# Decay exponents of the Mamba-2 scan: one 96-row matmul for four heads, one exponential per unit

### What is the reference?

```python
def ssd_scan(x, dt, a, bmat, cmat):
    ...
    xdt = (x * dt[..., None]).reshape(b, c, L, g, r, p)
    da = jnp.moveaxis((dt * a).reshape(b, c, L, g, r), 2, -1)
    a_cs = jnp.cumsum(da, axis=-1)
    ...
    seg = a_cs[..., :, None] - a_cs[..., None, :]
    lower = jnp.tril(jnp.ones((L, L), dtype=bool))
    decay_in = jnp.exp(jnp.where(lower, seg, -jnp.inf))
    cb = jnp.einsum('bclgn,bcsgn->bcgls', cm, bm)
    y_diag = jnp.einsum('bcgls,bcgrls,bcsgrp->bclgrp', cb, decay_in, xdt)
    decay_to_end = jnp.exp(a_cs[..., -1:] - a_cs)
    chunk_states = jnp.einsum('bclgn,bcgrl,bclgrp->bcgrpn', bm, decay_to_end, xdt)
    chunk_decay = jnp.exp(a_cs[..., -1])

    def step(state, inp):
        dec, new = inp
        return state * dec[..., None, None] + new, state
    ...
    y_off = jnp.einsum('bclgn,bcgrpn,bcgrl->bclgrp', cm, prev, jnp.exp(a_cs))
    return (y_diag + y_off).reshape(b, s, h, p)
```

### What does the change do?

The exponent of a pair (j, i) of a head is split into a term of the row and a term of the column. Both are computed once, ahead of the loop, transposed by fp32 matmuls into 16 rows (two directions by eight heads), split there into three bf16 parts, and placed by DMA into two 96-row operands, in which the other 48 rows select the head. In the loop one matmul then gives the exponents of four heads of a direction, and one adds the mask for four heads. A unit has one exponential over 1,024 columns with no bias, and ScalarE copies C B to a bf16 tile that VectorE multiplies by. The high and low parts of dt*A and the bf16 copy of the triangle go.

```diff
-                da_hi = sb5("da_hi", [128, 2, NT, 8], BF16)
-                da_lo = sb5("da_lo", [128, 2, NT, 8], BF16)
-                Tb16 = sb5("Tb16", [128, 2, 128], BF16)
-                ps_zz = [ps5(f"ps_zz{i}", [128, 512]) for i in range(4)]
+                zmov = sb5("zmov", [96, 16, 128], BF16)
+                zsta = sb5("zsta", [96, 16, 128], BF16)
+                ucd = sb5("ucd", [128, NT, 16])
+                delta = mixS[0:16, 0, :].rearrange("p (q k) -> p q k", k=128)
+                hfree = hT[0:16].rearrange("p a b -> p (a b)")
+                zpart = [hfree[:, 6144 * i:6144 * (i + 1)].rearrange("p (r z) -> p r z", r=3) for i in range(2)]
+                zres = hfree[:, 12288:16384].bitcast(F32)
+                nmask4 = sb5("nmask4", [128, 2, 4, 128], BF16)
+                cbb = [sb5(f"cbb{i}", [128, 128], BF16) for i in range(2)]
+                ps_zz = [ps5(f"ps_zz{i}", [128, 1024]) for i in range(2)]
...
+                    for k in range(2):
+                        if k == 0:
+                            T.wait_ge(v_set, 1)
+                        else:
+                            T.wait_ge(v_acs, 2)
+                        for half in range(2):
+                            for q in range(8):
+                                o_ = ps_zz[half][0:16, tk(q)]
+                                if k == 0:
+                                    ins = T.matmul(o_, lhsT=da[:, half, :, q], rhs=Tm[:, half, :], start=True, stop=True)
+                                else:
+                                    if q == 0:
+                                        T.wait_ge(v_zp, 3 * (half + 1))
+                                    c = half * 8 + q
+                                    ins = T.matmul(o_, lhsT=ucd[:, c, :], rhs=ident_f[:], start=True, stop=True)
+                            ins.then_inc(p_zT, 1)
+                    for half in range(2):
+                        T.wait_ge(v_zp, 6 + 3 * (half + 1))
+                    T.wait_ge(v_nm4, 2)
+                    T.wait_ge(d_delta, 96)
+                    T.wait_ge(d_zr, 96)
...
-                                T.wait_ge(v_Mt, u)
+                                T.wait_ge(a_cb, u)
...
+                            if u >= 2:
+                                T.wait_ge(a_Et, u - 1)
                             for d_ in range(2):
-                                zb = (u % 2) * 2 + d_
-                                if u >= 2:
-                                    T.wait_ge(a_Et, 2 * (u - 2) + d_ + 1)
-                                for hl in range(4):
-                                    h = g * 4 + hl
-                                    o_ = ps_zz[zb][:, tk(hl)]
-                                    T.matmul(o_, lhsT=da_hi[:, d_, c, h:h + 1].to_broadcast([128, 128]), rhs=Tb16[:, d_, :], start=True, stop=False)
-                                    T.matmul(o_, lhsT=da_lo[:, d_, c, h:h + 1].to_broadcast([128, 128]), rhs=Tb16[:, d_, :], start=False, stop=False)
-                                    ins = T.matmul(o_, lhsT=ident_b[:], rhs=nmask[:, d_, :], start=False, stop=True)
-                                ins.then_inc(p_zz, 1)
+                                o_ = ps_zz[u % 2][:, d_ * 512:(d_ + 1) * 512]
+                                T.matmul(o_, lhsT=ident_b[:], rhs=nmask4[:, d_].rearrange("p h k -> p (h k)"), start=True, stop=False)
+                                ins = T.matmul(o_, lhsT=zsta[:, c, :], rhs=zmov[:, d_ * 8 + g * 4:d_ * 8 + g * 4 + 4, :].rearrange("p h k -> p (h k)"),
+                                               start=False, stop=True)
+                            ins.then_inc(p_zz, 1)
...
-                    A.wait_ge(v_acs, 2)
+                    for k in range(2):
+                        for half in range(2):
+                            A.wait_ge(p_zT, 2 * k + half + 1)
+                            A.copy(zpart[k][:, 0, half * 1024:(half + 1) * 1024], ps_zz[half][0:16, :]).then_inc(a_zh, 1)
...
-                            for d_ in range(2):
-                                zb = (u % 2) * 2 + d_
-                                A.wait_ge(p_zz, 2 * u + d_ + 1)
-                                for hl in range(4):
-                                    ins = A.activation(Et[u % 2][:, d_ * 4 + hl, :], ps_zz[zb][:, tk(hl)], AF.Exp,
-                                                       bias=negu[:, d_, c, g * 4 + hl:g * 4 + hl + 1])
-                                ins.then_inc(a_Et, 1)
+                            A.wait_ge(p_zz, u + 1)
+                            A.activation(Et[u % 2][:].rearrange("p h k -> p (h k)"), ps_zz[u % 2][:], AF.Exp).then_inc(a_Et, 1)
+                        u = step - 2
+                        if 0 <= u < NU:
+                            A.wait_ge(p_cb, u + 1)
+                            if u >= 2:
+                                A.wait_ge(v_Mt, u - 1)
+                            A.copy(cbb[u % 2][:], ps_cbtr[:, 0:128]).then_inc(a_cb, 1)
...
-                    V.tensor_tensor(fl(negu), fl(negu), fl(acs), ALU.subtract).then_inc(v_acs, 1)
+                    V.tensor_tensor(ucd[:].rearrange("p c (d h) -> p d c h", h=8), negu[:], acs[:], ALU.subtract).then_inc(v_acs, 1)
...
+                    for d_ in range(2):
+                        V.tensor_copy(nmask4[:, d_], bc(nmask[:, d_, :], 4, 1, [128, 4, 128])).then_inc(v_nm4, 1)
+                    for k in range(2):
+                        for half in range(2):
+                            zh = slice(half * 1024, (half + 1) * 1024)
+                            V.wait_ge(a_zh, 2 * k + half + 1)
+                            V.tensor_tensor(zpart[k][:, 1, zh], ps_zz[half][0:16, :], zpart[k][:, 0, zh], ALU.subtract).then_inc(v_zp, 1)
+                            V.tensor_tensor(zres[:, zh], ps_zz[half][0:16, :], zpart[k][:, 0, zh], ALU.subtract).then_inc(v_zp, 1)
+                            V.wait_ge(v_zp, 6 * k + 3 * half + 2)
+                            V.tensor_tensor(zpart[k][:, 2, zh], zres[:, zh], zpart[k][:, 1, zh], ALU.subtract).then_inc(v_zp, 1)
...
-                            V.wait_ge(a_Et, 2 * u + 2)
-                            V.wait_ge(p_cb, u + 1)
+                            V.wait_ge(a_Et, u + 1)
+                            V.wait_ge(a_cb, u + 1)
...
-                            V.tensor_tensor(Mt[u % 2][:], Et[u % 2][:], bc(ps_cbtr[:, 0:128], 8, 1, [128, 8, 128]), ALU.mult).then_inc(v_Mt, 1)
+                            V.tensor_tensor(Mt[u % 2][:], Et[u % 2][:], bc(cbb[u % 2][:], 8, 1, [128, 8, 128]), ALU.mult).then_inc(v_Mt, 1)
...
+                def sp4():
+                    Y.wait_ge(g_delta, 1)
+                    Y.wait_ge(a_c, 32)
+                    for r in range(3):
+                        Y.dma_start(out=zsta[16 * r:16 * r + 16], in_=delta).then_inc(d_delta, 16)
+                        Y.dma_start(out=zmov[48 + 16 * r:64 + 16 * r], in_=delta).then_inc(d_delta, 16)
+                    Y.wait_ge(v_zp, 6)
+                    for r in range(3):
+                        Y.dma_start(out=zmov[16 * r:16 * r + 16], in_=zpart[0][:, r, :].rearrange("p (q k) -> p q k", k=128)).then_inc(d_zr, 16)
+                    Y.wait_ge(v_zp, 12)
+                    for r in range(3):
+                        Y.dma_start(out=zsta[48 + 16 * r:64 + 16 * r], in_=zpart[1][:, r, :].rearrange("p (q k) -> p q k", k=128)).then_inc(d_zr, 16)
+
                 def pool4():
                     G.wait_ge(v_tr, 12)
+                    g_then(G.memset(delta, 1.0))
+                    G.affine_select(out=delta, in_=delta, pattern=[[1, 16], [0, 128]], compare_op=ALU.is_equal,
+                                    fill=0.0, base=0, channel_multiplier=-1).then_inc(g_delta, 1)
```

More of the change, by code:

```diff
@@ L770, in build_nc @@
                 a_s5, v_s5, a_yn, p_tr5 = sem("a_s5"), sem("v_s5"), sem("a_yn"), sem("p_tr5")
+                g_delta, d_delta, v_nm4, p_zT, v_zp, a_zh, d_zr = (sem("g_delta"), sem("d_delta"), sem("v_nm4"), sem("p_zT"), sem("v_zp"),
+                                                                   sem("a_zh"), sem("d_zr"))
+                a_cb = sem("a_cb")
                 NU = 2 * NT
@@ L938, in dve4 @@
                     V.wait_ge(g_ssd, SSDC)
[L939 to L944, removed]
+                    V.tensor_tensor(da[:], dtsb[:], a_bc[:].rearrange("p (d h) -> p d h", h=8).unsqueeze(2).to_broadcast([128, 2, NT, 8]),
+                                    ALU.mult).then_inc(v_set, 1)
                     V.wait_ge(p_acs, 1)
@@ L1024, in pool4 @@
                                 G.tensor_tensor(yg[:], yg[:], zact[:, c, :], ALU.mult).then_inc(g_yg, 1)
+                sp4()
                 pe4()
```

### What did one profiled run look like?

One profiled execution on the slowest core, in us unless ns is written; L12 is line 12 of the kernel. 1 busy time (PEld: TensorE's weight loads), 2 busy tenths in 40 slices (PEclk: granted clock), 3 DMA queues, 4 the chain that ended last, 5 costly groups with the idle time before them and its releaser, 6 DMA issues.

```text
span 1412.2 us, 24793 instructions; the slowest of 8 cores (1407.1 to 1412.2 us)
## 1 busy us (share of the span) xinstructions
PE 1120.6 (79%) x7858; PEld 566.3 (40%) x7858; DVE 521.2 (37%) x911; ACT 670.3 (47%) x1320; POOL 467.4 (33%) x621
## 2 busy tenths in 40 slices
PE   2555447888888887799787432897999999999998
PEld 1333324444443443344477210443444444444444
DVE  3544442020111102132278665352614515416326
ACT  3544438989999892212389454463021121120220
POOL 6888885800000001000135543003142251341331
PEclk9877867999999998899999655998999999999999
DMA  6111007000000000000210000743131123213005
GB/s 135 52 50 48 2 1 91 2 2 1 2 2 2 2 1 1 1 1 0 40 23 3 1 1 0 164 129 65 30 59 32 31 35 56 31 30 61 1 0 239
DMA packets 26075, 50.42 MB, mean 36 GB/s; under 512 B 3040, under 2 KB 13536, under 8 KB 25952
## 3 DMA queue, kind: packets, MB, share of 16 engines
q0 software_dynamic: 18608, 23.56, 11.1%
q1 hardware_dynamic: 7344, 25.28, 5.2%
HBM read 64.01 MB, written 8.39 MB: 51 GB/s over the span
## 4 chain that ended last, share of the span: by engine, by line
PE 61%; issue 13%; POOL 10%; ACT 8%; DVE 6%; DMA 1%; POOLq 0%; DVEq 0%; ACTq 0%; SPq 0%
PE p_psU L1169 16%; PE p_psD L1181 16%; PE p_ps_o L491 8%; PE p_ps_l L481 8%; PE p_psX L680 4%; PE p_psC L671 2%; ACT s_PT L532 2%; PE p_psZ L641 2%; POOL s_yg L1024 2%; DVE s_x L1110 1%; ACT s_scr L1093 1%; ACT s_scr L929 1%; POOL s_Ktm L407 1%; DMA s_xt<-x 1%; POOL s_qtmp L414 1%
## 5 line engine op out<-in xcount | busy, mean ns | idle before, releaser
L532 ACT ACTIVATE s_PT<-p_ps_l,s_ksc 128x512 bf16<-128x512 f32 x512 | 297.8, 1104 | 10.9 <-PE p_ps_l L481 10.9
L1199 DVE TENSOR_TENSOR s_x<-s_x,p_psD 128x512 f32<-128x512 f32 x256 | 175.6, 687 | 269.0 <-PE p_psD L1181 268.6
L1190 ACT ACTIVATE s_rl<-p_psU 128x512 bf16<-128x512 f32 x128 | 76.5, 598 | 342.9 <-PE p_psU L1169 338.9
L1169 PE MATMUL p_psU<-s_hT,s_wup 128*128 128x512 bf16 x1024 | 223.6, 381 | 1.6 <-DVE s_hT L1105 1.6
L1181 PE MATMUL p_psD<-s_wdn,s_actT 128*128 128x512 bf16 x1024 | 222.3, 379 | 0.0
L481 PE MATMUL p_ps_l<-s_QT,s_KT 96*128 96x512 bf16 x512 | 198.7, 390 | 1.2 <-DVE s_QT L327 1.2
L491 PE MATMUL p_ps_o<-s_Vt,s_PT 128*128 128x65 bf16 x2048 | 147.9, 195 | 34.0 <-ACT s_PT L532 6.6
L1156 POOL TENSOR_TENSOR s_actT<-s_rl 128x512 bf16<-128x512 bf16 x128 | 133.2, 1041 | 121.0 <-ACT s_rl L1190 116.9
L491 PEld LDWEIGHTS p_ps_o<-s_Vt,s_PT 128*128 128x128 bf16 x2048 | 101.1, 98 | 173.4 <-issue 172.3
L1169 PEld LDWEIGHTS p_psU<-s_hT,s_wup 128*128 128x128 bf16 x1024 | 100.6, 98 | 123.3 <-issue 3.6
L1181 PEld LDWEIGHTS p_psD<-s_wdn,s_actT 128*128 128x128 bf16 x1024 | 100.1, 98 | 120.9
(11 more groups left out here) (210 smaller groups left out, 1700.4 us busy)
## 6 DMA issues: line engine op xcount, KB each, us to landing
s_xt<-x SPq DMA_DIRECT2D x32, 512.0 KB, 3.5
s_wup<-w_up POOLq DMA_DIRECT2D x8, 1024.0 KB, 9.2
s_wdn<-w_dn POOLq DMA_DIRECT2D x8, 1024.0 KB, 8.0
out<-s_x SPq DMA_DIRECT2D x16, 512.0 KB, 2.7
s_wB<-w_in POOLq DMA_DIRECT2D x8, 256.0 KB, 12.8
s_wo<-w_out POOLq DMA_DIRECT2D x8, 256.0 KB, 10.4
s_wB<-w_in POOLq DMA_DIRECT2D x8, 128.0 KB, 6.3
s_wA<-w_in POOLq DMA_DIRECT2D x8, 104.0 KB, 9.8
```

The lines of the kernel that those rows point to most:

```text
L532: A.activation(PT[i % NPT][:], ps_l[i % NPL][:], AF.Exp, scale=ksc[:, i % 16, split(i)[1]:split(i)[1] + 1]).then_inc(a_E, 1)
L1169: ins = T.matmul(psU[iu % 4][:], lhsT=wup[sl][:, dc, tk(fc)], rhs=hT[:, dc, tb * 512:(tb + 1) * 512], start=dc == 0, stop=dc == 7)
L1190: A.activation(rl[iu % 2][:], psU[iu % 4][:], AF.Relu).then_inc(a_rl, 1)
L1199: V.tensor_tensor(x1[:, t, cs], x1[:, t, cs], psD[n % 4][:], ALU.add).then_inc(v_acc, 1)
```

### What were the times without the change?

| What | Value |
|---|---|
| Measured time, median of 3 | 1414.57 us |
| Span of the profiled execution (slowest core; cores 1407.1 to 1412.2) | 1412.2 us |
| TensorE matmul busy | 1120.6 us, 79% |
| ScalarE busy | 670.3 us, 47% |
| VectorE busy | 521.2 us, 37% |
| GpSimd busy | 467.4 us, 33% |
| Scan set-up, end of the convolution to the first exponential | 693.5 to 701.7 us |
| First loop of the scan | 701.7 to about 785 us |
| TensorE in 722 to 743 us | busy 18.17 of 21.00 us, granted clock 0.92 |

### What happened to the run time?

Slower: a run takes 2.4% more time than it did.

The changed kernel takes 1447.76 us (median), the kernel before 1414.40 us in the same comparison. Their ratio is 1.0237, with a 95% interval of 1.0221 to 1.0254: 33 us slower, where 1421 us (1414 to 1428) had been forecast.

What follows compares the result with a forecast made beforehand. The prediction took ScalarE to limit the old scan and a GpSimd ring of 2.1 us a unit to cap the gain. It summed 1414.6 - 10 (scan) + 16.5 (set-up) = 1421 us, between 1414 and 1428.

Steps and rivals of the forecast that it cites:

- The set-up: Ahead of the first scan unit, every engine waiting: 20.6 us of added work, about 4 us filling time already spent, plus 16.5 us.
- The twelve subtractions: On VectorE ahead of the first unit: 1,024 elements each, about 1.21 us apiece, 14.5 us with little between them.
- The transfer: Behind the subtractions, ahead of the first unit: some 2.5 us.
- The case of subtractions at half the time on 16 partitions: Strongest way to the other side: 9 us before the scan, scan at 2.1 us a unit, 1409 us; faster by over 0.2%: 0.08.
- a scan loop of 2.25 us a unit, 10 us gained: Forward scan of 32 units: about 2.6 us a unit falls to an estimated 2.25 us, 82 to 72 us.
- ScalarE at 1.9 us a unit: Forward scan: one 1,024-column exponential of about 1.15 us replaces eight costing 2.2 us; with copies about 1.9 us a unit.
- GpSimd's ring of 4.2 us a chunk: Scan, per two units: state sum, t1, GpSimd's sum, xsw and state matmul in a chain, capping the gain at 2.1 us a unit.
- the small copy: ScalarE's copy of C B in each scan unit, counted as about 0.4 us of added ScalarE time.
- TensorE's clock: Possibly lower after the wait ahead of the first unit; given no size of its own, covered by the range 1414 to 1428 us.
- The forecast gain: Forward scan: 82 us becomes 72 us, a gain of 10 us.
- The forecast's 4.5 us a chunk: Forward scan: the estimate of 2.25 us a unit, waits of the other engines included, taken for a chunk of two units.
- a step that had been thought hidden: Ahead of the first unit: copies and transposes of the other half hide behind VectorE's subtractions, leaving little time between them.

### Why was the prediction wrong in the loop and near in the set-up?

The main cause of the 33 us is double: a set-up of 18.4 us that nothing hides, and a copy of C B queued behind the next exponential on ScalarE. Undoing the copy, with the product from PSUM again, gives 16.3 us back. The rest of the change, the single exponential and the 96-row matmul, made the loop only 1.6 us faster: 18.4 + 16.3 - 1.6 = 33.1 us. These are three differences in a row (set-up alone, 1433.1 us; copy undone, 1431.5 us; changed kernel, 1447.8 us), so they close by construction. The direction, slower, came as forecast, and the set-up is the forecast part of the reason; that the loop itself would lose was not foreseen.

- **The set-up was forecast at 16.5 us and costs 18.4.** With it alone ahead of the old loop the kernel took 1433.1 us against 1414.7. The mechanism was right, and three sizes in it were too small. The twelve subtractions took 1.21 us each as forecast, but 15.8 us from first to last instead of 14.5: VectorE stood still 1.33 us between the two operands, where ScalarE's copy waited for the fp32 transposes of the second. The transfer took 3.8 us from its issue to the first matmul, not 2.5. About 1 us for two copies of the mask on VectorE ahead of the first subtraction was not counted. The case of subtractions at half the time on 16 partitions did not occur.

- **The step that failed: a scan loop of 2.25 us a unit, 10 us gained.** The loop became 14.7 us slower (1447.8 against 1433.1 us), at 12.87 us for four units. The forecast found ScalarE at 1.9 us a unit, took GpSimd's ring of 4.2 us a chunk as the cap (the state, GpSimd's sum, its xsw, which is x times dt and the decays, and the state matmul that needs xsw) with a little added for waits, and put the small copy down as 0.4 us of ScalarE's time. It did not follow what waits for the copy. The copy of unit u-1 is issued behind the exponential of unit u, and the product of u-1 waits for it, although its own exponential is long done. With only two buffers of exponentials, exponential, copy and product (1.02 + 0.26 + 0.69 us and the waits between engines) become one serial line: 2.1 to 2.2 us a unit even where no state work interferes (exponentials at 720.99, 723.12, 725.24 and 727.43 us). Where TensorE's exponents are late, the product is late by the exponential and the copy on top, and the state work, GpSimd and TensorE's next wait are late with it.

- **That the copy in this place costs most of the loop's loss is shown by three kernels.** With the copy moved ahead of the exponential and nothing else the kernel took 1438.3 us, 9.5 us less: so much is the place alone. With no copy and the product from PSUM it took 1431.5 us. With the copy waited for in its old place and the product from PSUM, it took 1454.9 us. The last two have the same product (1.22 us) and the same GpSimd sum (1.26 us), and differ by 23.4 us. That is the copy and its place together, and it holds what the clock adds: the granted clock of the loop is 0.85 without the copy and 0.77 with it.

- **The 16-bit product is faster and partly pays for it elsewhere.** It takes 0.69 us when it meets none of GpSimd's work and up to 1.74 us otherwise, and GpSimd's sum into the partial output y takes 1.66 us beside it instead of 1.27. The kernel with the copy moved ahead (1438.3 us) is still 6.8 us slower than the one with the product from PSUM. The slowing of the two engines is a likely part of that. Another may be that with the copy ahead the exponentials stand behind it, and it waits 39.9 us in all for TensorE's C B. No run took these apart. The Trainium skill, "VectorE: DVE Perf Modes", section "What auto-detection actually checks", says that a two-input product goes at double rate if all its tensors are 16-bit, read and written with unit step; this trace agrees (0.69 against 1.22 us from PSUM). "GPSIMD Engine Reference" in the Trainium skill, section "Specifications", lists GpSimd's SBUF interfaces as shared with VectorE, with contention beside instructions that have two SBUF inputs; the 1.66 and 1.27 us agree.

- **TensorE's clock was left to the range, and cost about 6 us.** The loop's granted clock fell from 0.96 to 0.80. In 5 us stretches it stands between 0.50 and 1.00: two levels, 1.2 and 2.4 GHz, which change places within the stretches. It was 0.50 over 765 to 770 us, behind 3.50 us of waiting for xsw, and four matmuls of exponents at that level lasted 1.9 us where they last 1.0 at full clock. With six extra matmuls a chunk ahead of the wait the kernel took 1441.9 us instead of 1447.8, and without the copy 1425.6 (mean of two) instead of 1431.5. The kernel before did not suffer from it, probably because its 24 short matmuls a unit kept TensorE busy (68.2 of 84.3 us, against 65.4 of 95.7 in the changed one). The Trainium skill, "TensorE: Matmul & The Clock Gate", section "Part 1: The HAM clock gate (the "warmup" mystery)", has the array at 1.2 GHz by default and at 2.4 GHz only while it is kept busy; these traces agree.

- **The forecast gain was nearly there, behind both faults, and partly by luck.** With no copy and the clock held up, the exponentials spread over 73.1 us instead of 82.1, near the 72 us forecast, and the kernel took 1425.6 us, 11 us more than before: of the set-up's 18.4 us the loop gave 7.4 back. But what sets that loop is neither ScalarE nor the forecast ring of 4.2 us a chunk on GpSimd. It is VectorE, at 4.95 us a chunk: two products of 1.22 us, 0.54 us of wait for C B, and the state work. The forecast's 4.5 us a chunk lay 0.45 us below that; its total came near because the first units, which have no state work yet, take only 1.76 us each. The row of 4.95 us already stands in every second chunk read in the kernel before, 0.4 us below the others (5.38 us). The forecast read ScalarE as the limit and did not see how close the next one was.

### What carries over to other kernels?

Price a small new operation not by its own time but by its place in the queue: ask what stands in front of it, what that waits for, and who waits for the small result. After a big cut on the bounding engine, walk the ring of every other engine with its waits, for the room ends at the next ring (here at most 0.4 us a chunk away), and TensorE relieved of work may drop its clock and give the gain back. A one-time set-up in front of a loop is paid in full, and it has to be set against the whole gain of the loop, here 18 us against 7 at best.

### What did the runs show of the hardware that was not expected?

- An operation on 16 partitions is not cheaper than on 128: a subtraction of 1,024 fp32 elements took 1.20 to 1.21 us on VectorE with 16 partitions, against 1.21 us for a sum of as many with 128, and whether the output was bf16 or fp32 made no difference.
- Ninety extra matmuls of 512 columns made each of two kernels about 6 us faster, by raising the granted clock of the loop from 0.80 to 0.94 and from 0.85 to 0.98.
- The sixteen fp32 matmuls of the second operand kept TensorE busy for 6.16 us, those of the first for 3.68 us. The granted clock was 0.50 from 701.4 to 704.0 us, behind 4.12 us of waiting, and 1.00 under the first ones: a step that had been thought hidden opened a hole of 1.33 us in VectorE's row.
- Where VectorE's 16-bit product or its decay of the state, both with two inputs in SBUF, overlapped a GpSimd operation, the one that started second was lengthened by the overlap less some 0.14 us, and the first was not lengthened by it. In the changed kernel the product at 739.16 us overlapped an xsw for 0.62 us and took 1.17 us instead of 0.69. In the kernel with the copy ahead, a decay overlapped an xsw for 0.98 us and took 1.52 instead of 0.69. With the product from PSUM neither the product (1.22 us) nor GpSimd's sum (1.26 us) was lengthened.
